# S5's gated unit moved whole from the dilated-attention stage to the stick-breaking stage

## The diff under test

`S5Core` gets no gated-unit steps any more (`GLU_AT = ()`) and ends after its last output; GpSimd there only waits for the first two weight tiles and for the rows. In `stick_branch` TensorE issues the 64 products from a list: four ahead of the first unit, the other 60 spread evenly over the units, at the end of each step, gates (`part` 1, bank 1) before sums (`part` 0, bank 0). ScalarE makes exp(-x) of the gates, VectorE makes 1/(1 + exp(-x)) with a `tensor_scalar` and a `reciprocal` of 128x512, and later multiplies. The sync queue loads the third and fourth weight tile when the first two are used up.

```diff
--- before.py
+++ after.py
@@ -2850,6 +2850,8 @@
 Y_POOL, Y_DIL, Y_SB, Y_S5, Y_TILES = 0, 4, 6, 10, 14
 BRANCH_TILES = (4, 2, 4, 4)
 SKEW = 384
+GLU_LATE = (2, 3)
+GLU_AT = ()
 ROUND = 1.5 * 2.0 ** 23
 QT = 16
 SC = 16
@@ -2867,7 +2869,7 @@
         raw = c.nc.alloc_sbuf_tensor_at("mg_raw", [P, 2, BANK], F32, offset=MERGE_AT["raw"])
         dilated(c, io, proj, bias_parts, pool_kept, s5, rooms, heads, yT, xT, ident)
         c.end_stage()
-        stick_branch(c, io, proj, heads, raw, yT, xT, ident, ones)
+        stick_branch(c, io, proj, heads, raw, rooms, yT, xT, ident, ones)
         c.end_stage()
         merged, lead = merge(c, io, raw, branch_gates, yT, xT)
     second_feed_forward(c, io, xT, ident, gains, hid, h, saved, kept, merged, lead)
@@ -3495,7 +3497,7 @@
     qk_loaded = [c.sem(f"dil_qk{n}") for n in range(3)]
     v_loaded = [c.sem(f"v_in{s}") for s in range(2)]
     v_turned, v_taken, heads_loaded = c.sem("v_turned"), c.sem("v_taken"), c.sem("sb_heads01")
-    core = S5Core(c, io, s5, rooms, yT, (3, 7, 11, 15), (9, 13, 17, 21), (25, 27, 29, 31, 33, 35, 37, 39), v_loaded[1], (o_made, v_taken))
+    core = S5Core(c, io, s5, rooms, yT, (3, 7, 11, 15), (9, 13, 17, 21), GLU_AT, v_loaded[1], (o_made, v_taken))
 
     def turned_at(step):
         return [(j, step - at) for j, at in enumerate(TURN_AT) if at <= step < at + 2]
@@ -3797,7 +3799,7 @@
                 pass
 
 
-def stick_branch(c, io, proj, heads, raw, yT, spare, ident, ones):
+def stick_branch(c, io, proj, heads, raw, rooms, yT, spare, ident, ones):
 
 
     nc = c.nc
@@ -3828,11 +3830,41 @@
     z_ready, l_ready, sp_ready, hi_ready, lo_ready, sum_ready, arg_ready, r_ready, w_ready, pv_ready, y_ready, made, d_ready = (
         c.sem("sb_" + n + "_done") for n in ("z", "l", "sp", "hi", "lo", "sum", "arg", "r", "w", "pv", "y", "made", "d"))
 
+    glu = io["s5_w_glu_2"][0].rearrange("(k p) n -> p k n", p=P)
+    glu_gates, glu_exp, glu_summed, glu_done = (c.sem("sb_glu_" + n) for n in ("gates", "exp", "summed", "done"))
+    glu_loaded = {t: c.sem(f"sb_glu_loaded{t}") for t in GLU_LATE}
+    glu_jobs = [divmod(i, 2) for i in range(len(GLU_AT), 8)]
+    glu_products = [(i, part, k) for i in range(len(glu_jobs)) for part in (1, 0) for k in range(4)]
+    GLU_LEAD = 4
+
+    def glu_issued(u):
+
+        return 0 if u < -1 else min(len(glu_products), GLU_LEAD + (u + 1) * (len(glu_products) - GLU_LEAD) // (N - 4))
+
+    def glu_at(u, ready):
+
+        return [i for i in range(len(glu_jobs)) if glu_issued(u - 2) < 8 * i + ready <= glu_issued(u - 1)]
+
     def own(u):
         return units[u][2] >= 4 * units[u][1]
 
     if True:
         def side_pe(pe):
+            def glu_products_upto(first, last):
+                for i, part, k in glu_products[first:last]:
+                    t, n = glu_jobs[i]
+                    if k == 0 and part:
+                        if i:
+                            pe.wait_ge(glu_exp, i)
+                        if n == 0 and t in GLU_LATE:
+                            pe.wait_ge(glu_loaded[t], 32)
+                    if k == 0 and part == 0 and i:
+                        pe.wait_ge(glu_done, i)
+                    ins = nc.tensor.matmul(c.ps[:, part, :], rooms.cs[:, t % 2, part, k, :], rooms.y_rows[:, k, n * BANK:(n + 1) * BANK],
+                                           start=(k == 0), stop=(k == 3))
+                    if k == 3:
+                        ins.then_inc(glu_gates if part else glu_summed, 1)
+
             def logits(u):
                 h, half, kb, q0, n, _ = units[u]
                 if u >= 2:
@@ -3882,6 +3914,8 @@
                     pe.wait_ge(y_ready, ended[u - 2])
                 nc.tensor.matmul(c.ps[:, 6 + u % 2, q0:BANK], v[:, kb, h * SB_E:(h + 1) * SB_E], d[:, u % 4, q0:BANK],
                                  start=(n == 0), stop=(n == total - 1), skip_group_check=True).then_inc(pv_ready, 1)
+            glu_products_upto(0, GLU_LEAD)
+            pe.wait_ge(tri_loaded, 32)
             pe.wait_ge(made, 1)
             for u in range(2):
                 logits(u)
@@ -3897,6 +3931,7 @@
                     rest_of_block(u - 1)
                 if 2 <= u < N + 2:
                     values(u - 2)
+                glu_products_upto(glu_issued(u - 1), glu_issued(u))
                 yield
 
         def side_act(act):
@@ -3925,6 +3960,12 @@
                 if n == total - 1:
                     act.wait_ge(pv_ready, u + 1)
                     nc.scalar.copy(yT[:, Y_SB + h, half * BANK:(half + 1) * BANK], c.ps[:, 6 + u % 2, :]).then_inc(y_ready, 1)
+            def glu_gate(i):
+                act.wait_ge(glu_gates, i + 1)
+                if i >= 2:
+                    act.wait_ge(glu_done, i - 1)
+                nc.scalar.activation(rooms.room[:, i % 2, 0:BANK], c.ps[:, 1, :], ACT.Exp, scale=-1.0).then_inc(glu_exp, 1)
+
             soft(0)
             soft(1)
             yield
@@ -3935,6 +3976,8 @@
                     soft(u + 2)
                 if u >= 3:
                     emit(u - 3)
+                for i in glu_at(u, 4):
+                    glu_gate(i)
                 yield
 
         def side_pool(pool):
@@ -3982,6 +4025,19 @@
                 dve.wait_ge(sum_ready, u + 1)
                 nc.vector.tensor_tensor(d[:, u % 4, q0:BANK], d[:, u % 4, q0:BANK], c.ps[:, 4 + u % 2, q0:BANK],
                                         ALU.subtract).then_inc(arg_ready, 1)
+            def glu_sigmoid(i):
+                e = rooms.room[:, i % 2, 0:BANK]
+                dve.wait_ge(glu_exp, i + 1)
+                step(nc.vector.tensor_scalar(e, e, 1.0, 8.0e37, ALU.add, ALU.min))
+                step(nc.vector.reciprocal(e, e))
+
+            def glu_multiply(i):
+                t, n = glu_jobs[i]
+                dve.wait_ge(glu_summed, i + 1)
+                nc.vector.tensor_tensor(yT[:, Y_S5 + t, :].rearrange("p (k s) -> p s k", s=S5_L)[:, 4 * n:4 * n + 4, :],
+                                        c.ps[:, 0, :].rearrange("p (s k) -> p s k", k=S5_N),
+                                        rooms.room[:, i % 2, 0:BANK].rearrange("p (s k) -> p s k", k=S5_N), ALU.mult).then_inc(glu_done, 1)
+
             soft(0)
             soft(1)
             yield
@@ -3990,6 +4046,10 @@
                     args(u)
                 if u + 2 < N:
                     soft(u + 2)
+                for i in glu_at(u, 8):
+                    glu_multiply(i)
+                for i in glu_at(u - 1, 4):
+                    glu_sigmoid(i)
                 yield
 
         def side_sp(sp):
@@ -3998,6 +4058,10 @@
             sp.dma_start(spare[:, 4:8, :], proj[:, SB_TILE + 4:SB_TILE + 8, :]).then_inc(heads_loaded, 16)
             for k in range(2):
                 sp.dma_start(raw[:, k, :], branch_rows(io, k, 0)).then_inc(ahead_loaded, 16)
+            for t in (2, 3):
+                sp.wait_ge(glu_summed, 2 * t - 2)
+                for part in range(2):
+                    sp.dma_start(rooms.cs[:, t % 2, part], glu[:, :, t * P + part * BANK:(t + 1) * P + part * BANK]).then_inc(glu_loaded[t], 16)
             sp.wait_ge(ahead_loaded, 32)
 
     with nc.Block() as block:
@@ -4012,7 +4076,6 @@
 
         @block.tensor
         def _(pe):
-            pe.wait_ge(tri_loaded, 32)
             for _ in side_pe(pe):
                 pass
 
@@ -4320,7 +4383,7 @@
                                                                    "glu_gated", "glu_done", "zeroed"))
         self.in_loaded, self.out_loaded, self.y_stored = ([c.sem(f"s5_{n}{m}") for m in range(4)] for n in ("in", "mats", "stored"))
         self.glu_loaded = [c.sem(f"s5_glu_loaded{s}") for s in range(2)]
-        self.steps = at_glu[-1] + 5
+        self.steps = at_out[-1] + 3
         self.glu_banks = [(0, 1)] + [((7, 2), (0, 1))[i % 2] for i in range(7)]
 
     def pe(self, pe):
@@ -4514,8 +4577,9 @@
         load_glu(0)
         load_glu(1)
         back(3)
-        load_glu(2)
-        load_glu(3)
+        for slot in range(2):
+            pool.wait_ge(self.glu_loaded[slot], 32)
+        pool.wait_ge(self.y_back, 16 * 4)
 
 
 MERGE_AT = {"room": 52416, "bm": 60608, "cs": 64704, "raw": 72896, "chunk": 76992, "gates": 93376, "s0_hi": 101568, "s0_lo": 109760,
```

## The computation

```python
def s5_mixer(u, ...):
    ...
    y = jax.nn.gelu(y.reshape(B_, S_, S5_WIDTH))           # 1024 x 512
    gl = y @ w_glu.astype(f32)                             # 512 x 1024
    y = gl[..., :S5_WIDTH] * jax.nn.sigmoid(gl[..., S5_WIDTH:])
    return y

def stick_breaking_attention(qkv):
    ...
    def one_block(args):
        z = jnp.einsum('bhqe,bhke->bhqk', qb, kh) / math.sqrt(E)
        log_not = jnp.where(mask, jax.nn.log_sigmoid(-z), 0.0)
        excl = lax.cumsum(log_not, axis=3, reverse=True) - log_not
        w = jnp.where(mask, jnp.exp(jax.nn.log_sigmoid(z) + excl), 0.0)
        return jnp.einsum('bhqk,bhke->bhqe', w, vh)
    ...
```

## Baseline

| | |
|---|---|
| time, median of 3 runs | 3600.41 us (3597.42 to 3601.83) |
| span of the profiled execution | 3596.1 us (its own time is not listed apart from the three above) |
| mean granted TensorE clock | 0.956 |
| TensorE busy over the span | 3338.1 us (93%) |
| VectorE, ScalarE, GpSimd busy | 2127.8, 1296.9, 1280.6 us |
| gated unit's first and last product start | 2461.2 and 2519.3 us |
| first logits of the stick-breaking stage | 2526.1 us |

### One profiled run, no edit

The page is one execution under the profiler, slowest core; times in us unless marked ns, Lnnn a source line. Parts: engine busy times, 40 slices in busy tenths (PEclk is TensorE's granted clock), DMA queues, the critical chain, the costliest instruction groups (busy, mean ns, idle before and its releaser), DMA issues. The chain is left out here.

```text
span 3596.1 us, 43838 instructions
## 1 busy us (share of the span) xinstructions
PE 3338.1 (93%) x16295; PEld 2671.9 (74%) x16295; DVE 2127.8 (59%) x3017; ACT 1296.9 (36%) x2264; POOL 1280.6 (36%) x1039
## 2 busy tenths in 40 slices
PE   5699999889899999969999999889899979999998
PEld 3577777777688888757888887676567758888886
DVE  5346664454977677885333454474656475555686
ACT  3523343133433334432223333342741242223343
POOL 4121212111655530125454454371526225455011
PEclk7799999989999999989999999888999999999999
DMA  8621112123233337314555434462024423332652
GB/s 255 228 62 48 48 56 97 49 81 122 79 100 106 102 106 266 97 62 134 123 121 111 135 113 151 149 208 77 31 89 149 155 94 103 118 103 88 209 181 96
DMA packets 343340, 422.66 MB, mean 118 GB/s; under 512 B 22006, under 2 KB 249794, under 8 KB 341578
## 3 DMA queue, kind: packets, MB, share of 16 engines
q1 hardware_dynamic: 336008, 396.03, 35.4%
q0 software_dynamic: 6400, 16.94, 1.7%
q10 hardware_dynamic: 722, 6.89, 0.5%
HBM read 296.16 MB, written 122.98 MB: 117 GB/s over the span
## 5 line engine op out<-in xcount | busy, mean ns | idle before, releaser
L2350 POOL TENSOR_TENSOR up_w_lo<-up_w_sum,up_w_hi 128x512 fp32r<-128x512 f32 x176 | 250.2, 1450 | 344.1 <-ACT up_w_hi L2326 342.3
L3356 POOL TENSOR_TENSOR px_w_lo<-px_w_sum,px_w_hi 128x512 fp32r<-128x512 f32 x138 | 195.5, 1445 | 294.9 <-ACT px_w_hi L3167 294.9
L2350 POOL TENSOR_TENSOR up_w_lo<-up_raw,up_w_hi 128x512 fp32r<-128x512 f32 x132 | 201.5, 1541 | 128.8 <-ACT up_w_hi L2326 128.8
L1926 ACT CAST down_hi<-down_room 128x1024 fp32r<-128x1024 f32 x154 | 161.0, 1051 | 211.8 <-PE ps L2206 139.2
L1930 DVE TENSOR_TENSOR down_lo<-down_room,down_hi 128x1024 fp32r<-128x1024 f32 x154 | 189.9, 1238 | 75.0 <-ACT down_hi L1926 73.5
L2326 ACT CAST up_w_hi<-up_w_sum 128x512 fp32r<-128x512 f32 x176 | 99.8, 614 | 332.5 <-DVE up_w_sum L2339 332.5
L2544 PE MATMUL ps<-h_hi_at,up_w_hi 128*128 128x512 f32 x704 | 192.6, 396 | 24.9 <-DVE h_lo_at L2464 17.9
L768 PE MATMUL ps<-h_hi,stream_hi 128*128 128x512 f32 (+1 forms) x488 | 185.1, 379 | 23.9 <-POOL stream_lo L743 16.6
L2544 PE MATMUL ps<-h_hi_at,up_w_lo 128*128 128x512 f32 x704 | 190.7, 393 | 5.4 <-POOL up_w_lo L2350 5.4
L2544 PE MATMUL ps<-h_lo_at,up_w_hi 128*128 128x512 f32 x704 | 191.1, 394 | 0.0
L3167 ACT CAST px_w_hi<-px_w_sum 128x512 fp32r<-128x512 f32 x140 | 79.9, 617 | 306.3 <-DVE px_w_sum L3249 306.3
(11 more groups left out here) (608 smaller groups left out, 8170.4 us busy)
## 6 DMA issues: line engine op xcount, KB each, us to landing
up_raw<-in_w_up SPq DMA_DIRECT2D x88, 512.0 KB, 4.2
down_room<-hid_kept SPq DMA_DIRECT2D x154, 256.0 KB, 2.8
hid_kept<-up_out SPq DMA_DIRECT2D x44, 512.0 KB, 3.6
down_room<-in_w_down SPq DMA_DIRECT2D x88, 256.0 KB, 4.4
px_raw<-in_w_in SPq DMA_DIRECT2D x38, 512.0 KB, 5.2
proj_kept<-xT SPq DMA_DIRECT2D x34, 512.0 KB, 6.0
px_raw<-in_w_gate SPq DMA_DIRECT2D x32, 512.0 KB, 5.2
gates_kept<-xT SPq DMA_DIRECT2D x32, 512.0 KB, 6.0
```

Of the source, the lines that this page charges most:

```text
L1926: nc.scalar.copy(hi[:, u % R], both(u)).then_inc(hi_made, 1)
L2350: nc.gpsimd.tensor_tensor(w_lo[:, s, :], source(t, i), w_hi[:, s, :].bitcast(F32), ALU.subtract).then_inc(lo_made, 1)
L3356: nc.gpsimd.tensor_tensor(self.w_lo[:, s, :], self.source(t, i), self.w_hi[:, s, :].bitcast(F32), ALU.subtract).then_inc(self.lo_made, 1)
```

## Measured

The kernel needs nearly the same time, 0.43% more.

The changed kernel took 3615.93 us (median of 4 runs, 3608.97 to 3618.01) beside 3601.12 us before: ratio 1.0043, 95% interval 1.0031 to 1.0054, so it is slower by 11 to 19 us. Its profiled execution has a span of 3607.2 us.

A forecast was written before the change was run, and what follows sets the result against it. TensorE was taken as the bound in both stages. Hand-over -33, products +54.8, slow clock +3, reciprocal stalls +4 and filled idle time -16 us gave +13 us: 3613 us, 8 in 10 between 3602 and 3624.

The forecast's parts named there:

- The stage that loses the products: Dilated stage's tail after 2461 us: value block, softmax, blending and two copies left, 28 us; hand-over 33 us earlier.
- The four leading products: Ahead of the stick-breaking units: they meet the slow start at granted clock 0.50 and cost about 3 us more.
- The stage that gets the products: Stick-breaking stage: takes 64 products of 0.857 us, 54.8 us, less 16 us of idle time filled.
- A reciprocal: VectorE, stick-breaking stage: 3.4 us for 512 elements; with its addition about 0.5 us of stall, eight times.
- The sum: Whole kernel: -33 + 54.8 + 3 + 4 - 16 = +13 us.
- The strongest other way: Stick-breaking stage: waits filled, no reciprocal stalls, full clock; ends as now, 3600 us; within 0.2% given 0.22.

## Afterwards

### Why the prediction held

The forecast was 3613 us and slower; 3615.93 us was measured. **The main cause is that the products had hidden the blending of the dilated results.** In the old place 55 us of products on TensorE and 18 us of blending on VectorE (the three groups' results are scaled and added) ran side by side. Taking the products away exposed the blending, and where they went there was room for only about 15 us of them. With the blending left out of both, the two kernels take the same time (3596.19 us changed, 3598.32 us not changed); the blending is worth 16 us to the changed kernel and nothing to the kernel before.

- *The stage that loses the products hands over 33 us earlier, not 55.* It was 32.3 us in the pair of traces: after the last but one value block 30.2 us remain, where 62.5 us had been. In them VectorE blends for 19.1 us, and TensorE is busy 5.5 of 23.9 us at half the full clock. That 33 and 32.3 are so close is in part luck. In the kernel before, the first product had to wait for a DMA, 1.09 us in this profile and 4.3 us in another whose value blocks came 4.1 us sooner (the one without blending), and the hand-over came no earlier for it. By the clock of the traces the hand-over moved by 30 to 36 us (2486.9 to 2492.3 us in four profiles, of the changed kernel and its variants with the blending; 2522.7 us in the one before).
- *The four leading products cost 3 us, since they meet a slow clock.* The wait before the first logits grew from 3.5 to 5.9 us, 2.4 us; the granted clock was 0.59 in it. Part of this came back: in the kernel before the stick-breaking stage itself began at 0.50 (1.2 GHz), in the changed one, right behind the products, at 1.00, and VectorE's second subtraction of a sum starts 5.5 us after the first logits instead of 7.1 us. The products' other time lies under the load of the triangle matrices, which the first logits had to wait for in any case.
- *The stage that gets the products fills 16 us of idle time with them.* This put 54.8 + 3 - 16 = 41.8 us on the products. With all products and no reciprocals the time from the first logits to the merge grew from 121.2 to 161.6 us, so 40.4 us, 42.8 us with the 2.4 us ahead of it: 15 us were filled. The sum was right to a microsecond, but the 16 us were not worked out: the trace of before had 7 us of idle TensorE, and "as much again" makes 14.
- *A reciprocal takes 3.4 us and stalls the chain by 0.5 us, eight times, 4 us.* Its length was right (3.35 us). The stall was half of what it is: taking the reciprocals and their additions out shortens the time from the first logits to the merge by 8.4 us, 1.05 us a job. This is the term that was mis-sized. The trace of before could not show it: it depends on how much other work TensorE has in those steps. With half the products the same reciprocals cost 20.5 us.
- *The sum was +13 us.* The four measured lengths give -32.3 + 2.4 + 40.4 + 8.4 = +18.9 us in the profiled pair; the ratio of the runs, 1.0043, gives 11 to 19 us. Between the pair's +18.9 us and its spans' +11.1 us lie 3.4 us ahead and 4.3 us behind, which vary by as much from profile to profile. So the 3 us between forecast and measured time are closer than the terms were.
- *The strongest other way (products fill every wait, reciprocals stall nothing, the clock is full from the start, and the time stays at 3600 us) didn't come.* Products and reciprocals do fill the same waits: half the products left out save 11.5 us with the reciprocals in place and 23.6 us without them. The clock was full from the first logits on. But the steps together were already full.

One reading after the result failed: that leaving out half the products would save their own 27 us. It saved 12 us, because the reciprocals then stood in the open: TensorE's waits for VectorE behind them grew from 6.5 to 16.5 us. With the reciprocals out too, the second half of the products was worth 23.6 us.

### What to carry to other kernels

Before work is moved off a full engine, look for what runs beside it: the stage shrinks only to the length of the next engine's chain, here 30 of 62 us, and the engine stands idle there while most of the work is paid for elsewhere (42.8 of 54.8 us). In the stage that receives it, sum the engine's free time, and put long single instructions of the other engines against one step of the pipeline (here 3.35 us beside a mean step of 3.4 us, 161.6 us without reciprocals over 48 units). Two costs that hide each other can't be priced by taking one out: take out each and both, four cells in all.

### What the runs showed of the hardware

VectorE's reciprocal of f32 costs 6.5 ns an element (3353 ns for 512), eight times the addition of the same tile (417 ns). Exp, add and reciprocal were no cheap stand-in for the 0.60 us sigmoid of ScalarE, which had cost two table loads of 1.28 us over the eight tiles: they took 3.77 us of VectorE a tile and 8.4 us of the stage.

Four leading gated-unit products moved TensorE's slow start out of the stick-breaking stage: its first 4.9 us had a granted clock of 0.50 before, its first 10.2 us one of 1.00 after, behind 5.9 us of products at 0.59.

Four of GpSimd's subtractions of 128x512 began while the 0.42 us addition ran; they took 1.50 to 1.51 us, all others of that size 1.27 to 1.29 us, as without the addition and reciprocal (1.29 us at most). One of the four:

```profile
2543.57 0.42 DVE L4031 TENSOR_SCALAR s_room<-s_room 128x512 f32<-128x512 f32 x1
2543.61 1.51 POOL L3992 TENSOR_TENSOR sb_s_lo<-sb_t,sb_s_hi 128x512 fp32r<-128x512 f32 x1
...
2544.02 3.35 DVE L4032 RECIPROCAL s_room<-s_room 128x512 f32<-128x512 f32 x1
```

The Trainium skill's page "SBUF — State Buffer" (section "SBUF: two separate sides") says that VectorE and GpSimd share a pair of ports as an exclusive lock: a GpSimd operation, or a VectorE operation in a two-port mode or with two SBUF inputs (these only against a GpSimd operation that reads SBUF), holds it for its whole instruction if it starts first, and the other is blocked. The trace agrees only in part: the four are 0.22 us longer, where 0.38 us of the addition was still to run as each began, 0.04 us behind it. That fits a wait behind the addition, and none behind the 3.35 us reciprocal, in which the rest of each subtraction runs. In which mode the addition ran no trace shows.
